# A decoder block on one core: all four MLP groups by pairs of units, and the block moves of a turned unit on ScalarE alone

## The chip, the core and the metric

One core of a Trainium2 chip runs the whole kernel. The metric is the device time of one execution in microseconds (us); lower is better. Engines are named as in the profile: PE is TensorE (PEld its weight loads), DVE is VectorE, ACT is ScalarE, POOL is GpSimd, SP issues the loads.

## The reference, cut to what matters

A decoder block for 256 tokens with D = 2048, in float32. Four token mixers and an output projection come first and are the same before and after. What the change touches is the MLP behind them and the gate behind the MLP:

```python
v = rms_norm(h, g_mlp)
h = h + square(relu(v @ w_mlp_up)) @ w_mlp_down       # w_mlp_up (2048, 8192), w_mlp_down (8192, 2048)
h = h + sigmoid(h @ w_ple_gate) * (p @ w_ple_proj)    # w_ple_gate (2048, 2048)
out = rms_norm(h, g_final)
```

## The kernel before

**Arithmetic.** Each float32 operand is split into a high part and a rest, and a block product (128 rows by 512 columns, for one of the two halves of the tokens) is three matmuls: high by high, high by low, low by high. A weight tile is 256 rows of 512 columns, 512 KB. SP loads it into a ring of four slots (`raw`), ACT copies its high part (`split_hi`, L443), DVE subtracts to get the rest (`split_lo`, L450), and PE runs its four block products, 12 matmuls (`products`, L467 to L469, or `three`, L1040 to L1042). ACT and DVE walk the same list of tiles as PE with a lead of three tiles (`AHEAD`): at step i they split tile i + 3, and a slot is rewritten only when PE has used what stood there (`tile_used`). The high copy waits for that; the rest waits for the high copy; PE waits for the rest (`lo_done`). All other work of ACT and DVE is written into the same list by hand, behind the split of its step, and each engine runs its list strictly in order.

**The MLP.** The 8192 hidden columns are four groups. A group has four up units (512 columns of w_up, eight tiles each) and four down units (512 columns of h, eight tiles each, over the group's 2048 hidden columns).

- Groups 0 and 3 go by single units (`mlp_group`). An up unit's squared relu is turned (tokens to columns) for the down units in three parts: DVE transposes 32x32 blocks into PSUM (L526), ACT moves the 16 block groups to their partitions from PSUM to PSUM (`blocks`, L537, 5, 5 and 6 of them in three steps), and ACT and DVE write its high part and rest (`quad_hi`, `quad_lo`).
- Groups 1 and 2 are a loop (`pair_of_units`). Units go in four pairs: pairs 0 and 1 are the up units 0 to 3, pairs 2 and 3 the down units. A pair has 16 tiles, the two units' tiles alternating (`PAIR_ORDER`). In a *short step* the tile pair of one row range needs seven block products where there were eight: DVE makes four combinations of weight blocks from the raw tiles (L2192, L2195, L2196), ACT copies their high parts (L1409), DVE subtracts their rests (L2181), and PE runs 21 matmuls for the two tiles, not 24. The short steps are at tiles 4 and 10 of pairs 0, 1 and 3, and at tile 10 of pair 2: seven to a group. The second bank pair of PSUM holds the short steps' extra sums, so the turned unit can't be there; a unit's blocks are moved from SBUF to SBUF.

A short step's `lo_done` for its first tile is counted only after the four combinations are made. PE waits for it, later in the step for the combinations' rests (`comb_lo`).

**Turning a unit in the pair scheme.** Units 0 and 1 are turned in pair 1, units 2 and 3 in pair 2. The names c = 0 and c = 1 stand for the first and the second of the two. DVE transposes them at steps 0 and 3 (L2205). POOL moves the block groups 0 to 7 (L1535); ACT moves 8 to 15 (L1392), four at each of the steps 3, 4 (c = 0) and 6, 7 (c = 1). ACT writes the high part at steps 5 and 9 (L1447) and DVE the rest at steps 6 and 10 (L2215). Pair 2's tile 8 is the first that reads unit 2, and its tile 12 the first that reads unit 3:

```python
if p == PAIRS // 2 and i in (0, TPU, TPU + TPU // 2):
    pe.wait_ge(tp_lo, g * NCH + (TP_FF + {0: NCH - 2, TPU: NCH - 1}.get(i, NCH)))
```

At steps 12 to 15 of a pair DVE adds the extra sums (L2226 to L2229, four additions) and takes the units out of PSUM (L2239, or L2233 and L2241 for a down unit).

**Behind the MLP** the gate's four units run by single units again. Their operand is the turned h, four column blocks of 512 ("quads"). Before the change the first three quads are turned during the down units of group 3 and the last one during the gate's first tiles, all through PSUM.

Of the kernel before, what the change touches and what calls it, by code (L numbers as in the profile page):

```python
# [31 lines left out]
TK = 2  # L32
# [93 lines left out]
SHORT_TILES = [[2 * j for j in steps] for steps in SHORT]  # L126
SHORT_BEFORE = [sum(len(steps) for steps in SHORT[:p]) for p in range(PAIRS)]
SHORT_ALL = sum(len(steps) for steps in SHORT)
PAIR_ORDER = [(j, c) for j in range(TPU - 2) for c in range(2)] + [(j, c) for c in range(2) for j in (TPU - 2, TPU - 1)]
# [13 lines left out]
def lag(n):  # L143

    return BETWEEN - 1 if n == 1 else 0


def lag_mlp(n, first):
    return (lag(n) if first else 0) if n < NCH else lag(n - NCH)


def place_mlp(n, j, first):

    if n < NCH:
        return place(n, j) if first else (n, j)
    m, kj = place(n - NCH, j)
    return NCH + m, kj


def hybrid_layer(nc, a, out):  # L160
    ctx = ExitStack()
    with ctx:
# [245 lines left out]
        half_in = sem("half_in")  # L408
# [214 lines left out]
        def _(sp):  # L623
# [117 lines left out]
            def mlp_loads(g, first):  # L741
                for n in range(2 * NCH):
                    for j in range(TPU):
                        m, kj = place_mlp(n, j, first)
                        src = tile(a["w_up"], g * (NCH * TPU) + (m * TPU + kj)) if n < NCH else\
                            tile(a["w_down"], g * TPU + ((m - NCH) * (NFG * TPU) + kj))
                        load_tile(sp, g * (2 * NCH) + (U_FF + n), j, src)

# [13 lines left out]
            sp.dma_start(g_fin[:, :], a["g_final"]).then_inc(fin_in, 16)  # L762
            for n in range(NCH):
                for j in range(TPU):
                    m, kj = place(n, j)
                    load_tile(sp, U_PG + n, j, tile(a["w_pg"], m * TPU + kj))
            def store(tt, c0, c1):
                sp.dma_start(out[tt * P:(tt + 1) * P, c0:c1], h[:, tt, c0:c1]).then_inc(out_sem, 16)
# [15 lines left out]
        def _(pe):  # L784
# [239 lines left out]
            def mlp_group(g, first, final):  # L1024


                for n in range(2 * NCH):
                    up = n < NCH
                    for j in range(TPU):
                        m, kj = place_mlp(n, j, first)  # L1030
                        if first and m == 0 and kj in (0, TPU - 2):
                            pe.wait_ge(tp_lo, TP_H + (NCH if kj else NCH - 1))
                        if m == NCH and kj in (0, TPU - 2):
                            pe.wait_ge(tp_lo, g * NCH + (TP_FF + (NCH if kj else NCH - 1)))
                        products(pe, g * (2 * NCH) + (U_FF + n), j, g * (2 * NCH) + (G_FF + m), (G_FF + m) % 2,
                                 v_hi if up else f_hi, v_lo if up else f_lo, kj * TK, kj == 0, kj == TPU - 1)

# [6 lines left out]
            def pair_of_units(g, p):  # L1044
# [4 lines left out]
                pe.wait_ge(temps_free, g * PAIRS + (p - PAIRS + 1))  # L1049
                if p == 0:  # L1050
                    pe.wait_ge(grp_free, g * (4 * NCH) + (2 * G_FF - 2))
                for i, (j, c) in enumerate(PAIR_ORDER):
# [7 lines left out]
                    if j in SHORT[p]:  # L1060
                        if c:
                            continue
                        e, at_step = SEVEN.index(j), SHORT[p].index(j)
                        if at_step == 0:
                            pe.wait_ge(grp_free, g * (4 * NCH) + (2 * G_FF + 4 * p))
                        first, last = at_step == 0, at_step == len(SHORT[p]) - 1
# [9 lines left out]
                        if up:  # L1076
                            pe.wait_ge(up_sums_lo, len(SEVEN))
                        else:
                            pe.wait_ge(dn_sums_lo, g * len(SEVEN) + (e + 1 - len(SEVEN)))
                        three(main_bank(p, 1, 0), sh(4), sl(4), block(whi, s + 1, 1), block(wlo, s + 1, 1), False, False)\  # L1080
                            .then_inc(tile_used, 1)
                        n = 2 * (SHORT_BEFORE[p] + at_step - SHORT_ALL)
                        pe.wait_ge(comb_lo, g * (2 * SHORT_ALL) + (n + 1))
                        three(temp_bank(p, 1), sh(1), sl(1), t_high[:, 0, :], t_low[:, 0, :], first, last)
                        three(temp_bank(p, 3), sh(3), sl(3), t_high[:, 1, :], t_low[:, 1, :], first, last)
                        pe.wait_ge(comb_lo, g * (2 * SHORT_ALL) + (n + 2))
# [12 lines left out]
            mlp_group(0, True, False)  # L1099
            with pe.Fori(1, NFG - 1) as g:  # L1100
                for p in range(PAIRS):
                    pair_of_units(g, p)
            pe.wait_ge(temps_free, (NFG - 2) * PAIRS + 1)
            mlp_group(NFG - 1, False, True)

            for n in range(NCH):
                for j in range(TPU if n < NCH - 1 else 0):
                    m, kj = place(n, j)
                    g = G_PG + m
                    if m == 0 and kj in (0, TPU - 2):  # L1110
                        pe.wait_ge(tp_lo, TP_P + (NCH if kj else NCH - 1))
# [33 lines left out]
        def _(act):  # L1145
# [176 lines left out]
            def last_hi(k):  # L1322
                quad_hi(act, TP_P + k, side_of(TP_P + k), v_hi[:, 4 * k:4 * k + 4, :])

# [20 lines left out]
            def mlp_group(g, first, final):  # L1345
                for n in range(2 * NCH):
                    u = g * (2 * NCH) + (U_FF + n)
                    for j in range(TPU):
                        split_hi(act, u, j + AHEAD)
                        m, kj = place_mlp(n, j, first)  # L1350
                        if m < NCH and kj == TPU - 1:
                            group_ready(act, u, j)
                            for tt in range(TT):
                                act.activation(relu[m % 2][:, tt * C:(tt + 1) * C],
                                               acc[(G_FF + m) % 2][:, tt * C:(tt + 1) * C], ACT.Relu,
                                               scale=rstd[:, 1, tt:tt + 1]).then_inc(grp_free, 1)
                        t = j - lag_mlp(n, first)
                        if first and n == 0:
                            turned(t, TP_H + NCH - 1, side_of(TP_H + NCH - 1))
                        if 1 <= n <= NCH:  # L1360
                            turned(t, g * NCH + (TP_FF + n - 1), side_of(TP_FF + n - 1))
                        if final and n > NCH:
                            turned(t, TP_P + n - NCH - 1, side_of(TP_P + n - NCH - 1))
                        if t == 4 and 1 <= n <= NCH:
                            quad_hi(act, g * NCH + (TP_FF + n - 1), side_of(TP_FF + n - 1), f_hi[:, 4 * n - 4:4 * n, :])
                        if first and n == 6 and j in (2, 4):
                            act.wait_ge(up_sums, j // 2)
                            act.activation(up_high[:, j // 2 - 1, :, :], up_raw[:, j // 2 - 1, :, :], ACT.Copy)\
                                .then_inc(up_sums_hi, 1)
                        if first and n == 0 and t == 4:  # L1370
                            hidden_hi(NCH - 1)
# [1083 lines left out]
```

## Time and profile before

| what | value |
|---|---|
| median of three runs | 1561.65 us (1561.17 to 1561.66) |
| the profiled execution, its own time | 1561.7 us |
| its span, first to last instruction | 1559.9 us |
| group 0 starts on PE | 776.9 us into the span |
| groups 1 and 2 on PE (by pairs) | 951.6 to 1290.3 us |
| the gate starts on PE | 1464.4 us |

The time outside the span is 1.8 us. Times inside the span are counted from its first instruction. A matmul's recorded duration is longer than its turn on the engine since matmuls are pipelined: the distance between two starts is what one costs. An engine's idle time before an instruction stands in brackets in a timeline, with what ended it.

### The profile page before, as it was taken

The numbers are of one execution on the slowest core, as the hardware profiler recorded it, in microseconds if no ns is written. First come the engines' busy times: TensorE is split into PE (matmuls) and PEld (weight loads), VectorE is DVE, ScalarE is ACT, GpSimd is POOL, SyncE is SP. The second block draws the span as 40 slices with busy tenths as digits, with TensorE's granted clock in tenths as the row PEclk, the third lists the DMA queues.
The fourth block names the chain that finished last, engine by engine and source line by source line (L and its number), as shares of the span: only waits on it lengthen the run. The fifth ranks groups of instructions, "written<-read, shape, count | busy, mean of one in ns | idle before, by whom it ended". The sixth has DMA issues, their size and how long they took to land.

```text
span 1559.9 us, 20023 instructions
## 1 busy us (share of the span) xinstructions
PE 1550.9 (99%) x7144; PEld 1279.8 (82%) x7144; DVE 1175.2 (75%) x1429; ACT 946.8 (61%) x1358; POOL 205.3 (13%) x311
## 2 busy tenths in 40 slices
PE   9999999999999999999999999999999999999998
PEld 8888887878878888888888888888888888888887
DVE  6679988758999868886656566889789885656665
ACT  6574466665444555766687544776457755767754
POOL 0222386543000000000000000330003200000000
PEclk9999999999999999999999999999999999999999
DMA  9766567665666668877656666566566666666663
GB/s 328 264 199 189 159 209 228 193 205 180 212 206 207 200 210 295 282 252 228 197 177 203 202 191 188 192 212 190 189 215 192 199 208 186 199 196 195 217 195 128
DMA packets 93772, 324.32 MB, mean 208 GB/s; under 512 B 10864, under 2 KB 14448, under 8 KB 93296
## 3 DMA queue, kind: packets, MB, share of 16 engines
q1 hardware_dynamic: 93536, 322.88, 65.0%
q8 instruction: 51, 0.84, 0.2%
q14 instruction: 41, 0.34, 0.1%
q10 hardware_dynamic: 144, 0.26, 0.1%
HBM read 312.62 MB, written 10.49 MB: 207 GB/s over the span
## 4 chain that ended last, share of the span: by engine, by line
PE 99%; ACT 0%; issue 0%; ACTq 0%; DVE 0%; POOL 0%; DVEq 0%; POOLq 0%
PE ps L467 24%; PE ps L469 24%; PE ps L468 24%; PE ps L1040 7%; PE ps L1041 7%; PE ps L1042 7%; PE ps L808 0%; PE ps L805 0%; PE ps L1125 0%; PE ps L1124 0%; PE ps L1126 0%; PE ps L811 0%; PE ps L889 0%; PE ps L914 0%; PE ps L965 0%; PE ps L789 0%
## 5 line engine op out<-in xcount | busy, mean ns | idle before, releaser
L443 ACT ACTIVATE sb<-sb 128x1024 fp32r<-128x1024 f32 x538 | 566.9, 1057 | 484.6 <-PE ps L469 361.8
L450 DVE TENSOR_TENSOR sb<-sb,sb 128x1024 fp32r<-128x1024 f32 x524 | 640.9, 1231 | 284.5 <-ACT sb L443 275.8
L467 PE MATMUL ps<-sb,sb 128*128 128x512 f32 (+1 forms) x1664 | 647.4, 389 | 0.0
L468 PE MATMUL ps<-sb,sb 128*128 128x512 f32 (+1 forms) x1664 | 644.7, 387 | 0.0
L469 PE MATMUL ps<-sb,sb 128*128 128x512 f32 (+1 forms) x1664 | 644.6, 387 | 0.0
L467 PEld LDWEIGHTS ps<-sb,sb 128*128 128x128 f32 x1664 | 312.4, 188 | 68.8 <-issue 4.2
L469 PEld LDWEIGHTS ps<-sb,sb 128*128 128x128 f32 x1664 | 312.3, 188 | 64.4
L468 PEld LDWEIGHTS ps<-sb,sb 128*128 128x128 f32 x1664 | 312.4, 188 | 63.1
L1040 PE MATMUL ps<-sb,sb 128*128 128x512 f32 x498 | 193.8, 389 | 0.4 <-DVEq L2245 0.4
L1042 PE MATMUL ps<-sb,sb 128*128 128x512 f32 x498 | 193.7, 389 | 0.0
L1041 PE MATMUL ps<-sb,sb 128*128 128x512 f32 x498 | 193.7, 389 | 0.0
L1535 POOL COPY sb<-sb 32x256 f32<-32x256 f32 x64 | 56.7, 885 | 780.0 <-DVE sb L2205 777.7
L537 ACT ACTIVATE ps<-ps 32x256 f32<-32x256 f32 x336 | 117.9, 351 | 18.9 <-DVE ps L526 14.4
L1040 PEld LDWEIGHTS ps<-sb,sb 128*128 128x128 f32 x498 | 93.5, 188 | 20.2 <-DVE sb L450 0.8
L1042 PEld LDWEIGHTS ps<-sb,sb 128*128 128x128 f32 x498 | 93.5, 188 | 19.6
L1041 PEld LDWEIGHTS ps<-sb,sb 128*128 128x128 f32 x498 | 93.5, 188 | 19.2
L563 POOL COPY sb<-sb 32x256 f32<-32x256 f32 (+1 forms) x112 | 76.4, 682 | 189.0 <-DVE sb L555 184.6
L583 POOL COPY sb<-sb 32x192 f32<-32x192 f32 x128 | 71.2, 556 | 48.5 <-PE ps L918 31.2
L1538 POOL TENSOR_TENSOR sb<-sb,sb 128x1 f32<-128x1 f32 x1 | 0.6, 562 | 327.1 <-DVE sb L2326 327.1
L1409 ACT ACTIVATE sb<-sb 128x1024 fp32r<-128x1024 f32 x28 | 29.7, 1062 | 10.8 <-DVEq L2197 7.4
L2181 DVE TENSOR_TENSOR sb<-sb,sb 128x1024 fp32r<-128x1024 f32 x28 | 33.7, 1247 | 0.0
L2187 DVE TENSOR_TENSOR sb<-sb,sb 128x1024 fp32r<-128x1024 f32 x14 | 17.1, 1219 | 17.8 <-ACT sb L443 17.8
(276 smaller groups left out, 983.8 us busy)
## 6 DMA issues: line engine op xcount, KB each, us to landing
sb<-in_w_gate SPq DMA_DIRECT2D x128, 512.0 KB, 3.9
sb<-in_w_up SPq DMA_DIRECT2D x128, 512.0 KB, 4.2
sb<-in_w_down SPq DMA_DIRECT2D x128, 512.0 KB, 4.1
sb<-in_w_mix SPq DMA_DIRECT2D x56, 512.0 KB, 4.2
sb<-in_w_branch SPq DMA_DIRECT2D x32, 512.0 KB, 4.7
sb<-in_w_out SPq DMA_DIRECT2D x32, 512.0 KB, 4.2
sb<-in_w_pg SPq DMA_DIRECT2D x32, 512.0 KB, 3.6
gate_mem<-sb SPq DMA_DIRECT2D x16, 512.0 KB, 5.2
```

Source lines behind the costliest of these rows:

```text
L443: act.activation(whi[:, j % RING, :], raw[:, j % RING, :], ACT.Copy).then_inc(hi_done, 1)
L450: eng.tensor_tensor(wlo[:, j % RING, :], raw[:, j % RING, :], whi[:, j % RING, :].bitcast(F32), ALU.subtract).then_inc(lo_done, 1)
L467: pe.matmul(o, xh, w_h, start=first and k == 0, stop=False)
L468: pe.matmul(o, xh, w_l, start=False, stop=False)
L469: mm = pe.matmul(o, xl, w_h, start=False, stop=last and k == TK - 1)
L537: ins = act.activation(dst, src, ACT.Copy)
L563: ins = gp.tensor_copy(dst[32 * r:32 * r + 32, :, :, 32 * q:32 * q + 32], lane_strips(n, blocks)[32 * q:32 * q + 32, r])
L583: ins = gp.tensor_copy(dst[32 * r:32 * r + 32, :, 32 * q:32 * q + 32], src[32 * q:32 * q + 32, r])
L1040: pe.matmul(o, xh, w_h, start=start, stop=False)
L1041: pe.matmul(o, xh, w_l, start=False, stop=False)
L1042: return pe.matmul(o, xl, w_h, start=False, stop=stop)
L1535: ins = gp.tensor_copy(*pair_block(q % 2, i))
```

## The change

- All four groups go by pairs. Groups 0 and 3 lose `mlp_group`, and each gets seven short steps, but for the first pair of group 0, which keeps only the one at tile 10 (`SHORT_FIRST`): 27 short steps where there were 14.
- POOL moves no blocks of a turned unit any more. ACT moves all 16 from SBUF to SBUF, 5, 5 and 6 at steps 2, 3, 4 (c = 0) and 6, 7, 8 (c = 1). This holds in pairs 1 and 2 of every group.
- In the last pair of group 3 the first two quads of h are turned in the same way (`final`). Quad 2 is turned by DVE at step 15 of that pair and quad 3 at the gate's tile 1; ACT moves their blocks eight at a time at the gate's steps 0, 1 and 3, 4; DVE writes the rests at the gate's steps 3 and 6. PE now waits for two quads at the gate's first tile, for the third at tile 4 and for the last at row range 6 (the gate's ninth tile in PE's order).
- The last quad of v, the squares of h and the sums over tokens that the short steps need are made in the first pair of group 0.
- The final norm's weights are loaded after the gate's first unit.

The core of the diff (the counts of semaphores that only follow from the new order are left out):

```diff
+SHORT_FIRST = (5,)
+def short_steps(g, p):
+    return SHORT_FIRST if p == 0 and isinstance(g, int) and g == 0 else SHORT[p]
...
@@ SP
-            mlp_loads(0, True)
-            with sp.Fori(1, NFG - 1) as g:
+            for p in range(PAIRS):
+                pair_loads(0, p)
+            with sp.Fori(1, NFG) as g:
                 for p in range(PAIRS):
                     pair_loads(g, p)
-            mlp_loads(NFG - 1, False)
...
@@ PE
+                if first_pair:
+                    pe.wait_ge(tp_lo, TP_H + NCH - 1)
+                else:
+                    pe.wait_ge(temps_free, g * PAIRS + p)
...
+                    if first_pair and i == 2 * SHORT_FIRST[0]:
+                        pe.wait_ge(tp_lo, TP_H + NCH)
...
-            mlp_group(0, True, False)
-            with pe.Fori(1, NFG - 1) as g:
+            for p in range(PAIRS):
+                pair_of_units(0, p)
+            with pe.Fori(1, NFG) as g:
                 for p in range(PAIRS):
                     pair_of_units(g, p)
-            pe.wait_ge(temps_free, (NFG - 2) * PAIRS + 1)
-            mlp_group(NFG - 1, False, True)
+            pe.wait_ge(temps_free, NFG * PAIRS)
...
-                    if m == 0 and kj in (0, TPU - 2):
-                        pe.wait_ge(tp_lo, TP_P + (NCH if kj else NCH - 1))
+                    if m == 0 and kj in (0, 4, TPU - 2):
+                        pe.wait_ge(tp_lo, TP_P + {0: NCH - 2, 4: NCH - 1}.get(kj, NCH))
@@ ACT
+            def unit_hi(tp, c, dst):
+                act.wait_ge(tp_in, tp + 1)
+                act.activation(dst.rearrange("p k t -> p (k t)"), relu[c][:, :], ACT.Copy).then_inc(tp_hi, 1)
...
+                    if p in (1, 2) or final:
+                        tp = TP_P if final else g * NCH + (TP_FF + 2 * (p - 1))
+                        if i == 1 and not final:
+                            relu_square(1, p - 1)
+                        if i == 2:
+                            act.wait_ge(strips_done, tp + 1)
+                            act_blocks(0, range(0, 5))
+                        if i == 3:
+                            act_blocks(0, range(5, 10))
+                        if i == 4:
+                            act_blocks(0, range(10, 16)).then_inc(tp_in, 1)
+                        if i == 6:
+                            act.wait_ge(strips_done, tp + 2)
+                            act_blocks(1, range(0, 5))
+                        if i == 7:
+                            act_blocks(1, range(5, 10))
+                        if i == 8:
+                            act_blocks(1, range(10, 16)).then_inc(tp_in, 1)
+                        if i in (5, 9):
+                            c = int(i == 9)
+                            k = 4 * (c if final else 2 * (p - 1) + c)
+                            unit_hi(tp + c, c, (v_hi if final else f_hi)[:, k:k + 4, :])
...
-                        if i == 3:
-                            act.wait_ge(strips_done, g * NCH + (TP_FF + n + 1))
-                            act_blocks(0, range(8, 12))
-                        if i == 4:
-                            act_blocks(0, range(12, 16)).then_inc(tp_in, 1)
-                        if i == 6:
-                            act.wait_ge(strips_done, g * NCH + (TP_FF + n + 2))
-                            act_blocks(1, range(8, 12))
-                        if i == 7:
-                            act_blocks(1, range(12, 16)).then_inc(tp_in, 1)
...
+                    if n == 0 and j in (0, 3):
+                        act.wait_ge(strips_done, TP_P + (4 if j else 3))
+                        act_blocks(int(j == 3), range(0, 8))
+                    if n == 0 and j in (1, 4):
+                        act_blocks(int(j == 4), range(8, 16)).then_inc(tp_in, 1)
+                    if n == 0 and j in (2, 5):
+                        c = int(j == 5)
+                        unit_hi(TP_P + 2 + c, c, v_hi[:, 8 + 4 * c:12 + 4 * c, :])
@@ POOL
-            for g in range(1, NFG - 1):
-                for q in range(NCH):
-                    gp.wait_ge(strips_done, g * NCH + (TP_FF + q + 1))
-                    for i in range(8):
-                        ins = gp.tensor_copy(*pair_block(q % 2, i))
-                    ins.then_inc(half_in, 1)
@@ DVE
+            def unit_lo(tp, c, dst, hi):
+                v.wait_ge(tp_hi, tp + 1)
+                v.tensor_tensor(dst.rearrange("p k t -> p (k t)"), relu[c][:, :],
+                                hi.rearrange("p k t -> p (k t)").bitcast(F32), ALU.subtract).then_inc(tp_lo, 1)
...
+                    if final and i == 15:
+                        h_turn(2)
+                    if first_pair:
+                        if i == 0:
+                            v.wait_ge(grp_free, 2 * (G_WO + NCH))
+                            turn_h(NCH - 1, TP_H)
+                            v.wait_ge(tp_lo, TP_H + NCH - 1)
+                        if i in (1, 3):
+                            up_token_sums(int(i == 1))
...
+                    if n == 0 and j == 1:
+                        h_turn(3)
+                    if n == 0 and j in (3, 6):
+                        c = int(j == 6)
+                        unit_lo(TP_P + 2 + c, c, v_lo[:, 8 + 4 * c:12 + 4 * c, :], v_hi[:, 8 + 4 * c:12 + 4 * c, :])
```

## Rows read from the trace of the kernel before

**Rows 1.** The page, part 1: busy time, share of the span and instructions.

```profile
PE 1550.9 (99%) x7144; PEld 1279.8 (82%) x7144; DVE 1175.2 (75%) x1429; ACT 946.8 (61%) x1358; POOL 205.3 (13%) x311
```

**Rows 2.** Windows over pairs 1 and 2 of group 1: busy us (count) by engine, clock.

```profile
993.85:1036.01 42.16, 42.16 (x188) 34.91 (x187) 39.06 (x43) 33.80 (x47) 17.16 (x16) 1.00 0.60 189
1036.01:1078.85 42.84, 42.84 (x191) 35.47 (x190) 37.15 (x40) 31.02 (x42) 11.17 (x16) 1.00 0.65 199
```

**Rows 3.** Timeline of PE: into group 1; tile 12 of pair 1; of pair 2.

```profile
950.75 0.39 PE L469 MATMUL ps<-sb,sb 128*128 128x512 f32 x1
951.56 0.49 PE L1040 MATMUL ps<-sb,sb 128*128 128x512 f32 x1 [0.42 <-DVEq L2245]
...
1025.12 0.39 PE L1040 MATMUL ps<-sb,sb 128*128 128x512 f32 x1
...
1067.96 0.39 PE L1040 MATMUL ps<-sb,sb 128*128 128x512 f32 x1
```

**Rows 4.** Groups of instructions by line and shape: the three kinds of block move.

```profile
L537 ACT ACTIVATE ps<-ps 32x256 f32<-32x256 f32 x336 | 117.9, 351 | 18.9 <-DVE ps L526 14.4
...
L1535 POOL COPY sb<-sb 32x256 f32<-32x256 f32 x64 | 56.7, 885 | 780.0 <-DVE sb L2205 777.7
...
L1392 ACT ACTIVATE sb<-sb 32x256 f32<-32x256 f32 x64 | 26.5, 415 | 1.0
```

**Rows 5.** Timeline of ACT in pair 1 of group 1.

```profile
1002.30 1.06 ACT L1409 ACTIVATE sb<-sb 128x1024 fp32r<-128x1024 f32 x1 [0.57 <-DVEq L2197]
...
1013.52 1.06 ACT L443 ACTIVATE sb<-sb 128x1024 fp32r<-128x1024 f32 x1
...
1017.27 1.06 ACT L1409 ACTIVATE sb<-sb 128x1024 fp32r<-128x1024 f32 x1 [0.31 <-DVEq L2194]
1018.91 1.06 ACT L1409 ACTIVATE sb<-sb 128x1024 fp32r<-128x1024 f32 x1 [0.58 <-DVEq L2197]
1019.88 1.04 ACT L443 ACTIVATE sb<-sb 128x1024 fp32r<-128x1024 f32 x1
```

**Rows 6.** Timeline of DVE in pair 1 of group 1.

```profile
1014.62 1.23 DVE L2187 TENSOR_TENSOR sb<-sb,sb 128x1024 fp32r<-128x1024 f32 x1 [0.23 <-ACT sb L443]
1015.76 1.42 DVE L2192 TENSOR_TENSOR sb<-sb 128x1024 f32<-128x1024 f32 x1
...
1018.06 0.77 DVE L2196 TENSOR_TENSOR sb<-sb,sb 128x512 f32<-128x512 f32 x1
...
1022.05 1.22 DVE L450 TENSOR_TENSOR sb<-sb,sb 128x1024 fp32r<-128x1024 f32 x1
```

**Rows 7.** Timeline of ACT in pair 2 of group 1.

```profile
1044.36 1.06 ACT L443 ACTIVATE sb<-sb 128x1024 fp32r<-128x1024 f32 x1 [1.11 <-PE ps L1042]
...
1052.52 1.06 ACT L443 ACTIVATE sb<-sb 128x1024 fp32r<-128x1024 f32 x1 [0.56 <-PE ps L1042]
...
1060.95 1.06 ACT L1409 ACTIVATE sb<-sb 128x1024 fp32r<-128x1024 f32 x1 [0.51 <-DVEq L2197]
...
1062.87 1.04 ACT L1447 ACTIVATE sb<-sb 128x1024 fp32r<-128x1024 f32 x1
```

**Rows 8.** Timeline of DVE in pair 2 of group 1.

```profile
1056.93 1.22 DVE L2187 TENSOR_TENSOR sb<-sb,sb 128x1024 fp32r<-128x1024 f32 x1 [0.17 <-ACT sb L443]
...
1060.17 0.69 DVE L2196 TENSOR_TENSOR sb<-sb,sb 128x512 f32<-128x512 f32 x1
...
1066.37 1.22 DVE L2215 TENSOR_TENSOR sb<-sb,sb 128x1024 fp32r<-128x1024 f32 x1
```

**Rows 9.** The chain that ended last, at the start: start us, us, what.

```profile
5.22 0.85 PE ps L805 x2
...
7.45 0.46 PE ps L805 x2
```

**Rows 10.** Windows at the end of the kernel, columns as in rows 2.

```profile
1552.00:1554.00 2.00, 0.32 (x3) 0.11 (x1) 1.65 (x7) 1.63 (x2) 0.00 (x0) 1.00 0.71 287
...
1556.50:1557.00 0.50, 0.00 (x0) 0.00 (x0) 0.00 (x0) 0.00 (x0) 0.00 (x0) 0.57 1.02 389
```

More of the change, by code:

```diff
@@ L125, with short_count @@
 SHORT = [(2, 5), (2, 5), (5,), (2, 5)]
-SHORT_TILES = [[2 * j for j in steps] for steps in SHORT]
 SHORT_BEFORE = [sum(len(steps) for steps in SHORT[:p]) for p in range(PAIRS)]
 SHORT_ALL = sum(len(steps) for steps in SHORT)
+SHORT_FIRST = (5,)
+def short_steps(g, p):
+    return SHORT_FIRST if p == 0 and isinstance(g, int) and g == 0 else SHORT[p]
+def short_count(g, p, e, times, plus):
+    if isinstance(g, int) and g == 0:
+        return times * (sum(len(short_steps(0, q)) for q in range(p)) + e) + plus
+    return g * (times * SHORT_ALL) + (times * (SHORT_BEFORE[p] + e - len(SHORT[0]) + len(SHORT_FIRST)) + plus)
 PAIR_ORDER = [(j, c) for j in range(TPU - 2) for c in range(2)] + [(j, c) for c in range(2) for j in (TPU - 2, TPU - 1)]
@@ L1343, in _ @@
                         hidden_hi(n - 1)
[L1345 to L1371, printed above, removed]
-                            for tt in range(TT):
-                                if tt:
-                                    act.wait_ge(ssq_done, TT + tt)
-                                act.activation(junk[:, :], h[:, tt, :], ACT.Square, accum_out=ssq[:, 1, tt:tt + 1])\
-                                    .then_inc(ssq_done, 1)
-                        if first and n == 0 and j == TPU - 1:
-                            act.wait_ge(var_done, 2)
-                            act.activation(rstd[:, 1, :], ssq[:, 1, :], ACT.Sqrt).then_inc(std_done, 1)
-                            act.wait_ge(rstd_done, 2)
-                        if final and t == 4 and n > NCH:
-                            last_hi(n - NCH - 1)
@@ L1395, in pair_of_units @@
+            def pair_of_units(g, p, final=False):
+                first_pair = p == 0 and isinstance(g, int) and g == 0
+                tiles = [2 * j for j in short_steps(g, p)]
                 for i in range(2 * TPU):
@@ L1455, in _ @@
+            for p in range(PAIRS):
+                pair_of_units(0, p)
             with act.Fori(1, NFG - 1) as g:
@@ L1457, in _ @@
                     pair_of_units(g, p)
-            mlp_group(NFG - 1, False, True)
+            for p in range(PAIRS):
+                pair_of_units(NFG - 1, p, p == PAIRS - 1)
             def last_squares(n):
@@ L2242, in pair_of_units @@
                         ins.then_inc(grp_free, 2)
-            mlp_group(0, True, False)
-            v.sem_inc(temps_free, 1)
+            for p in range(PAIRS):
+                pair_of_units(0, p, link)
             with v.Fori(1, NFG - 1) as g:
@@ L2257, in _ @@
                 assert count[0] == PAIR_STEPS, count[0]
-            mlp_group(NFG - 1, False, True)
+            for p in range(PAIRS):
+                pair_of_units(NFG - 1, p, link, p == PAIRS - 1)
             def add_gated(n):
```

228 lines of the change are left out of this document (87 added, 141 removed).

## The prediction, made before the changed kernel ran

> **What bounds the kernel now.** I read the page first: PE is busy 99% of the span, VectorE 75%, ScalarE 61% [rows 1]. Such shares say little here, because PE could be busy and slow, so I looked at the distance between matmul starts next. Pair 1 of group 1 has 186 matmuls (12 tiles of 12 and two short steps of 21) in 42.16 us [rows 2]: 0.2267 us each, 2.72 us a tile, 4.76 us a short step. From 700 us to the gate's end nearly every start follows the one before it at this distance. The one exception is the way into the loop, where 0.81 us lie between two starts, with VectorE's signal on L2245 as what ended the wait [rows 3]. So PE's stream sets the end, and a matmul taken out is worth 0.2267 us as long as ScalarE and VectorE still deliver in time.
>
> The next question is how much in time they deliver. For that I laid the timelines of ScalarE and VectorE beside the tiles of PE, in the two pairs in which units are turned [rows 5 to 8]. The reader should see two dates. In pair 2 the rest of unit 3 (L2215) starts at 1066.37 and takes 1.22, so it is done at 1067.59 [rows 8]; PE starts tile 12, the first that needs it, at 1067.96 [rows 3]. That is 0.37 us to spare. In pair 1 the rest of tile 12 is done at 1022.05 + 1.22 = 1023.27 [rows 6], and PE needs it at 1025.12 [rows 3]: 1.85 us to spare. ScalarE meanwhile is idle for only 0.57 + 0.31 + 0.58 = 1.46 us between pair 1's step 2 and step 9 [rows 5], and for some 2.2 us in pair 2 up to the high part of unit 3 at 1062.87 [rows 7]. It has idle time in these pairs, 8.4 us in pair 1 and 11.8 in pair 2 [rows 2], but most of it comes after that date, where it helps nothing.
>
> **What the change removes.** 13 short steps more, each with 3 matmuls fewer: 39 x 0.2267 = 8.8 us. The wait into the loop goes as well, since the pair before it frees the same banks at its step 12: 0.81 - 0.23 = 0.6 us, with the slow matmul behind it 0.7 us [rows 3]. Together 9.5 us. POOL's 64 copies [rows 4] leave the trace; no wait on them shows in it. They slowed VectorE: the first combination took 1.42 us in pair 1 beside POOL [rows 6] and takes less without it; from the split of the first tile to the last combination pair 2 needs 1060.17 + 0.69 - 1056.93 = 3.93 us [rows 8], pair 1 4.21 us [rows 6]. I use 3.93 everywhere.
>
> **What it adds: 16 block moves on ScalarE in each turning pair.** One from SBUF to SBUF costs (26.5 + 1.0) / 64 = 0.43 us with the gap before it [rows 4], so 16 are 6.9 us. In groups 0 and 3 the price of all 32 changes from PSUM's 0.35 [rows 4] to this, and they are pressed into half the tiles, together with the combinations' copies. The Trainium skill ("ScalarE: Activation LUTs", What ACT_TABLE_LOAD costs) gives an ACTIVATE with immediate scale and bias 186 ns and 0.833 ns an element, less 93 ns back to back: 0.31 us for 256 elements, an estimate. The trace does not agree: 415 ns, and no overlap between these moves. By the page's figure the sum below would end at about 1580 us, by the row at 1600; I go by the row.
>
> *Pair 1 (four times).* Before the split of tile 10 ScalarE now has 21 moves where it had 12: 9 x 0.43 = 3.9 us, of which VectorE without POOL gives back 0.3. The split starts at 1013.52 [rows 5] + 3.6 = 1017.1 and ends at 1018.2. VectorE's chain of 3.93 us, at whose end the tile is released, ends at 1022.1, and PE can go on at about 1022.3. It is due at 1025.12 - 4.76 = 1020.4: 2 us late. The tile after it is later still. ScalarE moves five blocks (to 1020.3), copies half a tile, waits for the combinations, copies the second pair of them (to 1023.2), moves six blocks (2.6), and splits tile 12 (to 1026.9); VectorE adds 1.22 us; PE goes on at about 1028.3 and not at 1025.12. **Pair 1 loses 3.2 us.** Bounds: if ScalarE's idle time, the 1.1 us for which VectorE let the split of tile 12 lie (1022.05 - 1020.92 [rows 5, 6]) and the spare time are all used up, 6.9 - 1.5 - 1.1 - 1.85 = 2.5; if only the spare time is, 5.1.
>
> *Pair 2 (four times).* ScalarE enters it some 1.1 us later against PE than before (an estimate: the ledger of pair 1 carried on through VectorE's steps 10 to 15, at whose end the units' sums come out of PSUM late, and ScalarE's relu with them). From tile 5's split to the high part of unit 3 there are again 16 moves more, 6.9 us, less 2.2 of idle time that they fill: the rest of unit 3 comes 1.1 + 4.7 = 5.8 us later against PE, and 0.37 were to spare. **Pair 2 loses 5.4 us**, about 1.4 of them at tile 8 (the rest of unit 2 is late) and 4 at tile 12. Bounds: 4.3 without the late entry, 7.6 with nothing filled.
>
> Per group 8.6 us (6.8 to 12.7); four groups 34.4 us (27 to 51). Pairs 0 and 3 have no block moves and 16 tiles in which to catch up: nothing.
>
> *The last pair of group 3* turns two quads of h in the same steps. It has no relu before them, but VectorE's combinations set the pace there, so moves start about 0.4 us later: 3.6 us (2.5 to 5.1).
>
> *The gate's start.* VectorE leaves that pair late: with the rest of tile 15, four extra sums, two residual adds and the turn of quad 2 at the durations of pair 2, the sum that frees the gate's first bank lands about 1 us after PE is ready for it, and quad 2 is turned 4.5 us after the gate starts. From there: 16 moves 6.9, ScalarE's splits of tiles 4, 5 and 6 some 3.1, its high part of the quad 1.0, VectorE's rest of tile 6 and of the quad 2.4 (1.22 each), in all 17.9 us. PE needs the quad at tile 4, 4 x 2.72 = 10.9 us after the start: 7.0 us late. The fourth quad then lands just as PE comes to it. Together 8.0 us; 3.6 if VectorE were not late, 9.5 at the most.
>
> *The first pair of group 0* gets the last quad of v, the squares and the token sums, which lay in group 0 before too. VectorE's list for its first ten steps adds up to about 24 us of 27: hidden, nothing (up to 2 us if not). Moving the final norm's load behind 8 tiles of the gate costs nothing; its first user comes one unit later. Loads land 4 us after their slot is free and are split later than that even so.
>
> *The clock.* After the start, the first 512-column matmuls lie 0.43 us apart, and 2 us later 0.23 [rows 9]; at the end the granted clock falls to half about 4.3 us after PE's last matmul [rows 10]. A wait of 7 us at the gate may be long enough for the lower level (1.2 GHz); the bounds are 0 and 3 us (half of the 6 us or so from the kernel's start until the distance had come down), I take 1.5 in the middle. Waits of 4 us or less I take at nothing.
>
> **Sum**, against the profiled execution's own 1561.7 us (the median is 1561.65, so it holds for both): 1561.7 - 9.5 + 34.4 + 3.6 + 8.0 + 1.5 = 1599.7, rounded **1600 us**, 2.5% slower. At the low bounds 1561.7 - 9.5 + 27 + 2.5 + 3.6 = 1585.
>
> **Rivals.**
>
> 1. *The block moves fit into ScalarE's idle time*, and the change gives its 9.5 us: 1552 us, faster. For it: 8.4 and 11.8 us of idle time in the turning pairs against 6.9 us of moves [rows 2]. It decides where the rest of unit 3 is done by PE's tile 12: ScalarE would have to find 6.5 us before that date, and has 2.2 [rows 7]. 4 in 100.
> 2. *The clock falls in every long wait.* Four waits of about 4 us at pair 2's tile 12 are near the 4.3 us after which it fell at the end [rows 10]. Each fall costs up to 3 us [rows 9]: 1600 + 4 x 3 = 1612 us. Against it: no wait inside the kernel before is long enough to show one. 20 in 100. The Trainium skill ("TensorE: Matmul & The Clock Gate", Part 1) has the slow clock as the default that sustained activity lifts; the fall at the kernel's end agrees with it, at 0.57 on the way to 0.50.
> 3. *The lists give way more than the ledger allows.* VectorE loses POOL's drag in every short step (4.21 to 3.93 us [rows 6, 8]), enters pair 2 on time, and all idle time of ScalarE is filled: a group loses the low bound of 6.8 us, the gate 3.6, and the end is near 1585 us. It lies at the low end of the forecast's range.
>
> The forecast (1585 to 1610, rival 3 in it) 70 in 100, rival 2 20, rival 1 4; for 2 in 100 the removed matmuls and the added waits cancel, around 1562; 4 in 100 lie elsewhere above. About 0.2% is what a measurement of this kernel can tell from no change. Faster 0.04, within it 0.02, slower 0.94. The range that leaves out 2 in 10 is 1584 to 1615.
>
> **What the profile after would show.** The matmul records fall by 39. ScalarE stands without a gap from step 2 to step 9 in the turning pairs. PE's waits appear at tiles 10 and 12 of pair 1 (on VectorE's L450 or the signal behind the combinations), at 8 and 12 of pair 2 (on the rest of units 2 and 3), and once for 6 to 8 us at the gate's tile 4; pairs 0 and 3 stay at 0.2267 us a matmul. The forecast is wrong if ScalarE's moves run well below 0.43 us, if the waits at pair 2's tile 12 are under 2 us, or if PE's distance between matmuls doubles after a wait.

## The result, and the profile after

The changed kernel takes 1601.6 us (median of four runs, 1598.2 to 1603.1) against 1561.6: a ratio of 1.0254, 95% interval 1.0239 to 1.0269, 2.5% slower. 1600 us was forecast. The profiled execution is the shortest of the four, 1598.2 us with a span of 1596.4, so its span is 36.5 us longer than the 1559.9 of before.

The page of the changed kernel, part 1, answers to [rows 1]:

```profile
PE 1549.3 (97%) x7105; PEld 1271.7 (80%) x7105; DVE 1262.0 (79%) x1554; ACT 1016.9 (64%) x1468; POOL 147.8 (9%) x247
```

PE has 39 matmuls fewer (7144 before), as the 13 further short steps should give, and is still busy 97% of a longer span. ScalarE went from 61% to 64%. Neither share shows what happened; the list of PE's own waits does (who waited for whom: us in total, times, longest):

```profile
PE ps L1018 <- DVE sb L2095: 17.7, 8, 3.5
PE ps L1018 <- DVEq L2140: 8.9, 5, 2.1
PE ps L466 <- DVE sb L2095: 6.7, 1, 6.7
PE ps L1018 <- DVE sb L449: 4.2, 5, 0.9
...
PE ps L466 <- DVE sb L2199: 1.0, 1, 1.0
```

Before, PE's only wait there was 0.42 us into the loop [rows 3]; that one is gone. L2095 is the rest of a turned unit or quad (two waits in each of four groups, and one at the gate), L2140 the signal behind a short step's combinations, L449 the rest of a weight tile, L2199 a sum leaving PSUM. Five waits of a kind are four groups and the last pair.

Where they lie in group 1 is seen on PE's timeline; the first two are tiles 10 and 12 of pair 1, the others tiles 8 and 12 of pair 2 (answering to [rows 3]):

```profile
1024.99 0.50 PE L1018 MATMUL ps<-sb,sb 128*128 128x512 f32 x1 [1.68 <-DVEq L2140]
...
1030.90 0.50 PE L1018 MATMUL ps<-sb,sb 128*128 128x512 f32 x1 [0.85 <-DVE sb L449]
...
1064.88 0.49 PE L1018 MATMUL ps<-sb,sb 128*128 128x512 f32 x1 [1.00 <-DVE sb L2095]
...
1078.85 0.49 PE L1018 MATMUL ps<-sb,sb 128*128 128x512 f32 x1 [3.47 <-DVE sb L2095]
```

Counted by the starts of the matmuls (what lies between two beyond 0.2267 us), pair 1 lost 3.1 us in each group, pair 2 4.9 to 5.0, the last pair 3.5, the gate 1.2 before its first tile and 6.8 before tile 4, and slow matmuls after that 2.2 (they start 0.43 us apart, at the lower clock). These parts leave out starts that are less than 0.1 us late; with all of them it is 46.5 us. The work that was taken out gives back 9.5, 8.8 for the matmuls and 0.7 for the way into the loop. Another 0.5 us lies ahead of the change: in this execution the matmuls were ahead by that much before group 0. 46.5 - 9.5 - 0.5 = 36.5, the two spans' difference.

ScalarE in pair 2 shows why (timelines, answering to [rows 7]; PE is some 6 us later here than before). Tile 5's split before the change:

```profile
1042.21 1.04 ACT L443 ACTIVATE sb<-sb 128x1024 fp32r<-128x1024 f32 x1
```

And after it, from that split on:

```profile
1049.15 1.04 ACT L442 ACTIVATE sb<-sb 128x1024 fp32r<-128x1024 f32 x1
1050.10 2.12 ACT L1329 ACTIVATE sb<-sb 32x256 f32<-32x256 f32 x5
1052.22 1.06 ACT L442 ACTIVATE sb<-sb 128x1024 fp32r<-128x1024 f32 x1
1053.31 2.12 ACT L1329 ACTIVATE sb<-sb 32x256 f32<-32x256 f32 x5
...
1069.71 1.06 ACT L1354 ACTIVATE sb<-sb 128x1024 fp32r<-128x1024 f32 x1 [0.31 <-DVEq L2139]
1070.80 2.55 ACT L1329 ACTIVATE sb<-sb 32x256 f32<-32x256 f32 x6
1073.38 1.06 ACT L442 ACTIVATE sb<-sb 128x1024 fp32r<-128x1024 f32 x1
1074.34 1.04 ACT L1335 ACTIVATE sb<-sb 128x1024 fp32r<-128x1024 f32 x1
...
1081.89 1.06 ACT L442 ACTIVATE sb<-sb 128x1024 fp32r<-128x1024 f32 x1 [3.19 <-PE ps L1020]
```

From tile 5's split at 1049.15 to the high part of unit 3 (L1335) at 1074.34 it never waits for PE any more, only 0.31 us for VectorE. Five moves take 2.12 us. The stretch from the split to that high part was 20.66 us before (1042.21 to 1062.87 [rows 7]), with 2.2 of waiting in it; now it is 25.19, and the rest of unit 3 comes after PE is there. The last row shows where ScalarE's idle time went: 3.19 us of it, behind the date.

The gate, in the windows (columns as in [rows 2]; the figure right behind POOL's is PE's granted clock):

```profile
1502.50:1507.00 4.50, 0.40 (x2) 0.00 (x0) 1.93 (x3) 4.44 (x7) 0.00 (x0) 1.00 0.55 220
1507.50:1513.50 6.00, 3.93 (x9) 3.14 (x10) 3.24 (x3) 5.84 (x13) 0.00 (x0) 0.50 0.58 175
1514.50:1520.00 5.50, 5.50 (x26) 4.54 (x25) 2.64 (x3) 3.47 (x4) 0.00 (x0) 1.00 0.46 162
```

PE stands idle from 1502.9 on, ScalarE is busy the whole time, and some 4 us into the wait the clock falls to 0.50 (1.2 GHz). PE starts again at 1509.57:

```profile
1509.57 0.80 PE L466 MATMUL ps<-sb,sb 128*128 128x512 f32 x1 [6.67 <-DVE sb L2095]
```

From there to the window's end at 1513.50, in 3.9 us, it gets nine matmuls done, where the next stretch of 5.5 us holds 26.

### The profile page after: what moved, and what is told of

Its sections match the earlier page's. It is cut to its first block and busy times, and to the rows that moved or that the text cites. A ratio compares the mean times of both kernels' runs of the same rounds, so it can differ in the third digit from the quotient of the medians.

```text
span 1596.4 us, 20473 instructions
## 1 busy us (share of the span) xinstructions
PE 1549.3 (97%) x7105; PEld 1271.7 (80%) x7105; DVE 1262.0 (79%) x1554; ACT 1016.9 (64%) x1468; POOL 147.8 (9%) x247
## 5 line engine op out<-in xcount | busy, mean ns | idle before, releaser
L442 ACT ACTIVATE sb<-sb 128x1024 fp32r<-128x1024 f32 x525 | 550.3, 1057 | 444.7 <-PE ps L468 267.1
L449 DVE TENSOR_TENSOR sb<-sb,sb 128x1024 fp32r<-128x1024 f32 x498 | 608.0, 1230 | 223.1 <-ACT sb L442 214.8
L466 PE MATMUL ps<-sb,sb 128*128 128x512 f32 (+1 forms) x1152 | 449.5, 390 | 7.6 <-DVE sb L2095 6.7
L467 PE MATMUL ps<-sb,sb 128*128 128x512 f32 (+1 forms) x1152 | 446.3, 387 | 0.0
L468 PE MATMUL ps<-sb,sb 128*128 128x512 f32 (+1 forms) x1152 | 446.2, 387 | 0.0
L1018 PE MATMUL ps<-sb,sb 128*128 128x512 f32 x997 | 390.0, 391 | 30.8 <-DVE sb L2095 17.7
L1019 PE MATMUL ps<-sb,sb 128*128 128x512 f32 x997 | 388.1, 389 | 0.0
L1020 PE MATMUL ps<-sb,sb 128*128 128x512 f32 x997 | 388.1, 389 | 0.0
L1329 ACT ACTIVATE sb<-sb 32x256 f32<-32x256 f32 x320 | 132.6, 414 | 8.3 <-DVE sb L2084 4.3
L1354 ACT ACTIVATE sb<-sb 128x1024 fp32r<-128x1024 f32 x54 | 57.1, 1058 | 17.1 <-DVEq L2139 11.4
L2123 DVE TENSOR_TENSOR sb<-sb,sb 128x1024 fp32r<-128x1024 f32 x54 | 63.5, 1218 | 0.0
L2129 DVE TENSOR_TENSOR sb<-sb,sb 128x1024 fp32r<-128x1024 f32 x27 | 32.9, 1217 | 34.1 <-ACT sb L442 34.1
L536 ACT ACTIVATE ps<-ps 32x256 f32<-32x256 f32 x144 | 50.5, 351 | 5.5 <-DVE ps L525 3.5
```

The lines of the kernel that those rows point to most:

```text
L442: act.activation(whi[:, j % RING, :], raw[:, j % RING, :], ACT.Copy).then_inc(hi_done, 1)
L449: eng.tensor_tensor(wlo[:, j % RING, :], raw[:, j % RING, :], whi[:, j % RING, :].bitcast(F32), ALU.subtract).then_inc(lo_done, 1)
L466: pe.matmul(o, xh, w_h, start=first and k == 0, stop=False)
L467: pe.matmul(o, xh, w_l, start=False, stop=False)
L468: mm = pe.matmul(o, xl, w_h, start=False, stop=last and k == TK - 1)
L1018: pe.matmul(o, xh, w_h, start=start, stop=False)
```

## The experiments

Each was compared with the kernel before on its own chip (1561.4 to 1561.5 us there).

**Eight moves.** Does the loss hang on the number of ScalarE's moves, or on the pairs in groups 0 and 3 themselves?

```diff
-                        if i == 2:
-                            act.wait_ge(strips_done, tp + 1)
-                            act_blocks(0, range(0, 5))
                         if i == 3:
-                            act_blocks(0, range(5, 10))
+                            act.wait_ge(strips_done, tp + 1)
+                            act_blocks(0, range(8, 12))
                         if i == 4:
-                            act_blocks(0, range(10, 16)).then_inc(tp_in, 1)
+                            act_blocks(0, range(12, 16)).then_inc(tp_in, 1)
...
-                        act_blocks(int(j == 3), range(0, 8))
+                        act_blocks(int(j == 3), range(8, 12))
```

> The changed kernel with only block groups 8 to 15 of every turned unit and quad moved, by ScalarE at steps 3, 4, 6 and 7 (four at a time, also at the gate); groups 0 to 7 are left out, nobody moves them. Theory (ScalarE's list is late): no wait of PE over 0.3 us in the turning pairs, the removed matmuls show in full (9.5 us), the gate still waits 1 to 2 us: 1553 to 1555 us. Rival (the pair scheme itself in groups 0 and 3, the combinations on VectorE or the unrolled code, is what costs; the moves only come on top): above 1580 us.

1553.8 us, ratio 0.9951 (0.9935 to 0.9968). PE's waits from group 0 to the gate's end:

```profile
PE ps L466 <- DVE sb L2091: 1.7, 1, 1.7
```

That is the gate's tile 4; in the pairs there is none. The pairs in groups 0 and 3, their combinations on VectorE and the first pair cost nothing: the rival is out. Take ScalarE's eight further moves a unit away, and the whole loss of the pairs is gone.

**Twelve moves.** The same kind of edit, with moves at steps 2, 3, 4 and 6, 7, 8 as in the changed kernel:

```diff
-                            act_blocks(0, range(0, 5))
+                            act_blocks(0, range(4, 8))
...
-                            act_blocks(0, range(5, 10))
+                            act_blocks(0, range(8, 12))
...
-                            act_blocks(0, range(10, 16)).then_inc(tp_in, 1)
+                            act_blocks(0, range(12, 16)).then_inc(tp_in, 1)
```

> The changed kernel with 12 of the 16 block groups moved, four at each of the steps 2, 3, 4 and 6, 7, 8, and six at a time at the gate; four are left out. Theory (a move costs nothing until idle and spare time of its pair are used up, then its full 0.43 us): 8 moves more a pair than before the change are 3.4 us; pair 1 loses 0 to 0.5 us, pair 2 1 to 2, the last pair 0 to 1, the gate 3 to 5: 1560 to 1566 us. Rival (each move costs its share from the first on): half way between eight moves and sixteen, about 1577 us.

1577.3 us (ratio 1.0102, 1.0085 to 1.0119): the rival's number, and not mine. The parts say more than the sum. Pair 1 lost 0.3 us with twelve moves (0 with eight, 3.1 with sixteen): a threshold, as the theory says. Pair 2 lost 2.1 to 2.3 (0 and 4.9), more than the 1 to 2 expected: four moves more a unit cost 2.2 and the next four 2.7, so pair 2 does not tell the theory from the rival. The gate, whose two quads each went from 8 and 8 moves in two steps to 6 and 6, lost 6.3 (3 to 5 expected). All waits together are 17 us, just beyond the 7 to 16 that were expected, and 6.4 us more are slow matmuls behind four of them, for which I had allowed nothing. Without these the time would be some 1571 us, so it is the clock that brings it to the rival's number. Group 1's pair 2, where PE's wait ends at 1070.16:

```profile
1070.16 0.49 PE L1018 MATMUL ps<-sb,sb 128*128 128x512 f32 x1 [2.12 <-DVE sb L2095]
```

```profile
1067.00:1071.00 4.00, 1.88 (x9) 1.25 (x8) 3.33 (x4) 3.01 (x4) 0.00 (x0) 1.00 0.60 162
1072.00:1074.50 2.50, 2.50 (x7) 1.92 (x7) 2.40 (x5) 0.03 (x1) 0.00 (x0) 0.50 0.83 246
```

The clock fell after a wait of 2.1 us, and only when PE was at work again: up to 1071.00 it is still at 1.00.

**GpSimd's half back.** The changed kernel with the moves of before the change, in all groups and the last pair (the gate's two late quads stay ScalarE's):

```diff
+            for q in range(NFG * NCH + 2):
+                gp.wait_ge(strips_done, TP_FF + q + 1)
+                for i in range(8):
+                    ins = gp.tensor_copy(*pair_block(q % 2, i))
+                ins.then_inc(half_in, 1)
```

> The whole computation of the changed kernel, but GpSimd moves block groups 0 to 7 in pairs 1 and 2 of all groups and in the last pair, and ScalarE 8 to 15 at steps 3, 4, 6, 7, as before the change. The gate's quads 2 and 3 stay on ScalarE. Theory: PE's waits in the turning pairs go (under 0.3 us each), the gate's wait at tile 4 falls from 6.8 to about 5 us since VectorE comes out of the last pair in time: 1556 to 1560 us. Rival (GpSimd's drag on VectorE at the short steps, now in four groups, takes the place of ScalarE's lateness): waits of 1 to 2 us at each tile 10, 1565 us or more.

1560.2 us (1559.6 to 1560.7); the ratio to before is 0.9991 (0.9981 to 1.0001), which can't be told from no change. It is at the upper end of what was expected, which had 5 us for the gate and nothing for the clock. The pairs have no wait, so GpSimd's drag costs nothing there and the rival is out, and one wait is left, at the gate, with 2.5 us of slow matmuls behind it:

```profile
PE ps L467 <- DVE sb L2098: 5.6, 1, 5.6
```

So the gate's start alone eats 8.3 (by the starts) of the 9.5 us that the removed work is worth.

**The moves alone.** The kernel before, with the 16 moves on ScalarE in groups 1 and 2 and nothing else of the change.

> The kernel before with one part of the change alone: in the loop's groups 1 and 2 ScalarE moves all 16 block groups at steps 2, 3, 4 and 6, 7, 8, GpSimd none. Theory: what a group lost in the changed kernel, 3.1 us in pair 1 and 4.9 in pair 2, in two groups: 16 us, 1577 to 1579 us. Rival (the loss needs the short steps in all four groups or what they leave behind): within 3 us of 1561.6 us.

1582.3 us, ratio 1.0131 (1.0114 to 1.0148). The starts give 3.05 and 4.95 us in group 1 and 3.07 and 4.92 in group 2, 16.0 in all as expected, and again slow matmuls of 4.6 us (2.96 and 1.60), which were not. The clock is at 0.50 after both long waits; behind the first:

```profile
1076.50:1082.00 5.50, 5.50 (x14) 4.24 (x14) 4.41 (x6) 0.39 (x1) 0.00 (x0) 0.50 0.80 266
```

The rival is out: in groups 1 and 2 the moves cost the same without the rest of the change. For groups 0 and 3 the run with eight moves says it, where the loss went with the moves.

**The gate's order.** The changed kernel, with PE's list at the gate changed so that the late quads are needed later:

```diff
+GATE = [(0, 0), (0, 1), (0, 2), (0, 3), (1, 0), (1, 1), (1, 2), (1, 3),
+        (0, 4), (0, 5), (1, 4), (0, 6), (0, 7), (1, 5), (1, 6), (1, 7)]
-                    m, kj = place(n, j)
+                    m, kj = place_gate(n, j)
```

> The whole computation of the changed kernel with another order of the gate's first two units alone: row ranges 0 to 3 of unit 0, 0 to 3 of unit 1, and only then 4, 5 and so on, so that PE comes to the third quad at its ninth tile (21.8 us after the gate's start) and to the fourth at its twelfth. ScalarE and VectorE do what they did. Theory: the 6.8 us of waiting at the gate and the 2.2 us of slow matmuls behind it go, the 1.2 us before its first tile and all waits in the pairs stay: 9 us less than the changed kernel, 1589 to 1594 us. Rival (the waiting only moves to the ninth tile): 4 us or more of it show there, above 1596 us.

1600.0 us (1595.9 to 1601.2): 1.6 less than the changed kernel, and not 9. The wait for the quad is gone, and nothing waits for it at the ninth tile, so the rival, whose number this is, is wrong too as I put it. Something I had left out came in its place. With eight moves in one step, ScalarE splits the next weight tile late, and PE, which no longer stands at tile 4, runs into that. ScalarE's timeline, and PE's starts beside it:

```profile
1502.97 3.41 ACT L1337 ACTIVATE sb<-sb 32x256 f32<-32x256 f32 x8 [4.26 <-DVE sb L2092]
1506.40 1.06 ACT L450 ACTIVATE sb<-sb 128x1024 fp32r<-128x1024 f32 x1
1507.48 3.40 ACT L1337 ACTIVATE sb<-sb 32x256 f32<-32x256 f32 x8
1510.91 1.06 ACT L450 ACTIVATE sb<-sb 128x1024 fp32r<-128x1024 f32 x1
...
1513.77 3.40 ACT L1337 ACTIVATE sb<-sb 32x256 f32<-32x256 f32 x8
1517.18 1.06 ACT L450 ACTIVATE sb<-sb 128x1024 fp32r<-128x1024 f32 x1
1518.26 3.40 ACT L1337 ACTIVATE sb<-sb 32x256 f32<-32x256 f32 x8
1521.68 1.06 ACT L450 ACTIVATE sb<-sb 128x1024 fp32r<-128x1024 f32 x1
```

```profile
1513.28 0.50 PE L474 MATMUL ps<-sb,sb 128*128 128x512 f32 x1 [0.96 <-DVE sb L457]
...
1519.55 0.50 PE L474 MATMUL ps<-sb,sb 128*128 128x512 f32 x1 [0.53 <-DVE sb L457]
1524.15 0.47 PE L474 MATMUL ps<-sb,sb 128*128 128x512 f32 x1 [1.59 <-DVE sb L457]
```

The last of the three is at the ninth tile, for that tile's own weights. The gate still loses 5.0 us of its 8.0. In the profiled execution the saving of 3.0 and the 2.2 of slow matmuls there were more than lost to the clock: it fell after all four waits at pair 2's tile 12 (7.3 us of slow matmuls), in the changed kernel's after none, and the span is 1598.0 us against 1596.4. So the total does not tell what the order is worth; the gate does, some 5 us.

**Both mends.** GpSimd's half in the pairs, and the gate in the new order.

> Both mends, whole computation: GpSimd moves block groups 0 to 7 in the pairs, and the gate runs in the other order. Theory: PE has no wait of over 0.3 us from group 0 to the gate's end, and all that the change took out shows, 39 matmuls and the wait into the loop, 9.5 us: 1552 to 1553 us, below both kernels. Rival (something else of the change costs too and was hidden behind the waits): 1555 us or more.

1554.6 us, ratio 0.9957 (0.9943 to 0.9970): below both kernels, 2 us above the forecast and short of the rival's 1555. PE still waits at the gate's weight tiles, 2.7 us by the starts:

```profile
PE ps L475 <- DVE sb L458: 2.1, 2, 1.6
```

That this is the eight moves in one step again, the next version shows.

**GpSimd's half at the gate too.** The two late quads get the same treatment, four moves of ScalarE to a step (the edit against the version before this one):

```diff
-            for q in range(NFG * NCH + 2):
+            for q in range(NFG * NCH + 4):
...
-                        act_blocks(int(j == 3), range(0, 8))
+                        act_blocks(int(j == 3), range(8, 12))
```

> Both mends and GpSimd's half for the gate's third and fourth quad too (ScalarE moves four at a time at the gate's steps 0, 1, 3, 4). Whole computation. In the version before this one PE waited 2.6 us at the gate for rests of weight tiles, behind eight moves in one step of ScalarE. Theory: those waits go, PE has none over 0.3 us, and the 9.5 us show in full: 1552 to 1553 us. Rival (GpSimd's half comes late, and ScalarE, waiting for it before a quad's high part, holds the next tiles' splits): 2 us or more of waiting stay, 1554 us or more.

1551.65 us (1551.58 to 1552.01), ratio 0.9938 (0.9925 to 0.9952), 0.6% faster than before, and the best version here. PE has no wait from group 0 to the gate's end; the list of its waits holds one line, from the kernel's first microsecond:

```profile
PE ps L790 <- POOL sb L1498: 1.0, 1, 1.0
```

1561.5 - 1551.65 = 9.8 us: the 9.5 that the removed work is worth, in full. The 0.3 on top is less than the 0.5 us by which the profiled executions differ before group 0.

**Forms of a move.** What is a move's 0.43 us made of? By the Trainium skill ("ScalarE: Activation LUTs", What ACT_TABLE_LOAD costs) 0.31 was estimated in the prediction. In the first form of this edit a move reads and writes one run of 256 columns and goes to other partitions; in the second it keeps its partitions, in pieces of 32 columns.

```diff
-                    ins = act.activation(*pair_block(c, m), ACT.Copy)
+                    b, r = m // 4, m % 4
+                    if c == 0:
+                        ins = act.activation(relu[c][32 * r:32 * r + 32, b * S:(b + 1) * S],
+                                             pair_lane[c][32 * b:32 * b + 32, r * S:(r + 1) * S], ACT.Copy)
+                    else:
+                        dst, _ = pair_block(c, 4 * r + b)
+                        ins = act.activation(dst, pair_block(c, m)[1], ACT.Copy)
```

> The changed kernel with 16 moves of the same size on ScalarE, but to other places, so that the output is not the reference's: c = 0 moves 256 columns in one run from partitions to other partitions, c = 1 moves the 32-column pieces within the same partitions. It asks what the 0.43 us of a move are made of. Theory (it is the size and SBUF as source and destination): both forms take 0.41 to 0.42 us and the kernel's time stays at 1596 to 1603 us. Rival (the scattered pieces or the change of partitions cost): one of the two forms takes 0.31 to 0.36 us, and the waits of pairs 1 and 2 shrink by 8 or 16 times the difference.

A single run, 1596.3 us. The lines of the two forms (duration in ns: least, median, most):

```profile
L1331 ACT ACTIVATE sb<-sb x160: 396/416/420, 828.8 to 1502.5; 32x256 f32<-32x256 f32 x160
```

```profile
L1335 ACT ACTIVATE sb<-sb x160: 395/400/420, 840.6 to 1511.8; 32x256 f32<-32x256 f32 x160
```

The durations hardly differ, so by these the theory holds. The distances between starts do, and neither the theory nor the rival had foreseen it. Six of the first form in a row, and five of the second:

```profile
835.18 2.55 ACT L1331 ACTIVATE sb<-sb 32x256 f32<-32x256 f32 x6
...
840.62 1.75 ACT L1335 ACTIVATE sb<-sb 32x256 f32<-32x256 f32 x5
```

Six of the first take 2.55 us (0.43 each), five of the second 1.75 (0.35 each). Start by start, the second form's are 0.30 to 0.32 us apart where a move uses the partitions of the one ahead of it, and 0.41 where it goes on to the next 32; the first form's are 0.41 to 0.43. So moves overlap by some 0.1 us only where the partitions stay. There the trace agrees with the 93 ns of overlap that the Trainium skill ("ScalarE: Activation LUTs", What ACT_TABLE_LOAD costs) gives; across partitions it does not.

It is the starts that count for PE, and by them the rival was right in part, for the second form. PE's waits for turned units in the pairs fell from 17.7 to 14.4 us, and those at tiles 10 and 12 of pair 1 and the last pair from 8.9 to 6.6 and from 4.2 to 1.8:

```profile
PE ps L1018 <- DVE sb L2101: 14.4, 8, 2.6
```

Each of the waits at pair 2's tile 12 is still 2.6 us, and the clock fell after all four in this execution. That took back in slow matmuls most of what the shorter waits gave, so the total hides them.

**Another order of the moves.** If it is the destination's partitions that count, the order alone would help.

```diff
-                    ins = act.activation(*pair_block(c, m), ACT.Copy)
+                    ins = act.activation(*pair_block(c, 4 * (m % 4) + m // 4), ACT.Copy)
```

> The changed kernel, whole computation, with ScalarE's 16 moves of a unit in another order alone: the four that write the same 32 partitions follow each other (before, each wrote other partitions than the one ahead of it). In the run of move forms, moves with the same destination partitions as the one ahead started 0.30 to 0.32 us apart, all others 0.41 to 0.43; there the source partitions changed with the destination's, so it isn't told which of them matters. Theory (the destination does): some 10 to 12 of the 16 starts are 0.31 us apart, a unit's moves cost 1.2 to 1.3 us less, pair 1 waits 0.3 to 1 us and pair 2 2 to 3 in place of 3.1 and 4.9, and the time is 1573 to 1583 us. Rival (a change of either kind costs): starts stay 0.41 to 0.43 us apart, 1596 to 1603 us.

1604.4 us (1603.2 to 1605.2), starts still 0.41 to 0.43 us apart, waits the same as in the changed kernel (17.7 us on L2095, for one). The theory falls, and the rival's starts hold (1604.4 us is a little above its 1596 to 1603): for moves to overlap, neither source nor destination may change. Whether a move within its partitions differs from one across them beyond that isn't told apart here, since in a transposition each pair of partitions comes once.

## Why the prediction was right

*What bounds the kernel.* Right: the dates read from [rows 3] and [rows 6 to 8] decided, 0.37 us to spare in pair 2 and 1.85 in pair 1. With eight moves PE never waits in the pairs, with twelve pair 1 starts to and pair 2 is two microseconds late.

*What is removed.* Right: 9.5 us by the starts and 9.5 forecast, and the last mended version gets it whole.

*Pair 1.* 3.2 us forecast, 3.05 to 3.13 measured, by the steps of the ledger. It had VectorE's last combination end at 1022.1 on the times of before. Group 1 runs 2.8 us later in the changed kernel, which makes 1024.9, and the last row below ends at 1024.09 + 0.69 = 1024.78 (VectorE's timeline from the rest of the split to the last combination, answering to [rows 6]):

```profile
1020.84 1.23 DVE L2129 TENSOR_TENSOR sb<-sb,sb 128x1024 fp32r<-128x1024 f32 x1 [0.72 <-ACT sb L442]
1021.99 1.22 DVE L2134 TENSOR_TENSOR sb<-sb 128x1024 f32<-128x1024 f32 x1
...
1024.09 0.69 DVE L2138 TENSOR_TENSOR sb<-sb,sb 128x512 f32<-128x512 f32 x1
```

From the first row's start to the last row's end the chain takes 3.94 us; 3.93 was used.

*Pair 2.* 5.4 forecast, 4.9 to 5.0 measured, of which 1.2 at tile 8 (1.4). The late entry is there: ScalarE's split of tile 5 starts 7.4 us after PE enters the pair, 6.2 before, so 1.2 (1.1). The high part of unit 3 is 5.7 us later against PE (5.8). What was left out is that VectorE had let it lie a little before: from the high part to the rest it took 3.5 us then [rows 7, 8] and 3.2 now.

*The last pair and the gate.* 3.6 forecast, 3.5 measured; 1 and 7.0 forecast, 1.2 and 6.8 measured. For the fourth quad PE didn't wait, as forecast. The low bound of 3.6 for a VectorE that is not late has no working, and it was too low: with GpSimd's half back nothing waits before the gate's first tile, and tile 4 still lost 5.8 by the starts. What the ledger doesn't name is a second shortage behind the long wait, the splits of the gate's weight tiles, which the two versions with the new order brought out.

*The clock.* 1.5 us forecast, 2.2 in the profiled execution, at the gate and nowhere else. A doubled distance after a wait was also named as a sign that the forecast is wrong. It came (0.43 us behind the gate's wait), but the sum had 1.5 us for just this, so that sign was put too wide. The step "waits of 4 us or less I take at nothing" failed as a rule: it held in this execution and not in others. The four executions have mean clocks of 0.997, 0.995, 0.993 and 0.995 with 1598.2, 1601.4, 1603.1 and 1601.7 us. The lower means say that the longer ones spent more time at the lower clock. That it was in pair 2 no trace of theirs shows; it is argued from the profiled executions of the other versions, where a fall behind a wait of 2.1 to 3.6 us cost 1.4 to 2.9 us. Rival 2's "up to 3 us" a fall held as a bound, and it was right in part: its 1612 us did not come.

*The other rivals.* The moves didn't fit into ScalarE's idle time, though it has more than their sum: in the changed kernel's profile its idle time still lies behind the date. The lists didn't give way as rival 3 wanted.

*The number.* The sum was forecast as 1599.7 and came to 1598.2 in the profiled execution: pair 2 took some 0.4 us a group less, the clock 0.7 more, the microseconds before group 0 were 0.5 less, and the other terms are within 0.2. The median, 1601.6, lies on the other side of the forecast, by what the other executions have beyond the profiled one. The mechanism was right term by term; that the median is within 2 us of 1600 is partly luck, since a pair 2 forecast 1.6 us too long stands against falls of the clock that the sum had left out.

*One reading was wrong without effect.* Loads are not always split later than they land. ScalarE waits for them at times, before the change for 0.87 us in pair 1 and after it for 1.90 in the last pair, but behind the steps in which the moves are made.

## What to carry to other kernels

An engine that runs its list in order isn't judged by its busy share, nor by whether new work fits into its idle time, but by the idle and spare time ahead of each date at which the bounding engine needs something of it: of 11.8 us idle in a pair, only 2.2 lay ahead of the date, with 0.4 of spare time. When two scarce things meet at one place, mending the first shows the second (the quad, then the splits behind it), so a mend is measured together with the list of waits and not by its own wait alone. Work on an engine that nobody waits for (GpSimd's eight moves at 0.9 us each) can be the cheapest there is.

## What the runs showed of the hardware that was not expected

- ScalarE's small copies overlap by 0.1 us only when each has the partitions of the one ahead of it: 0.30 to 0.32 us from start to start, and 0.41 to 0.43 where source or destination partitions change, at the same 0.40 to 0.42 us of duration (the run of move forms, the changed kernel and the other order of moves).
- The clock fell to 1.2 GHz after waits as short as 2.1 us, and not after every one of 3.6: after none of four in the changed kernel's profiled execution, after all four in that with the gate's other order. What decides it in a given execution is open. Each fall cost 1.4 to 2.9 us.
